# Index stage of a hybrid decoder layer: four heads to a turn, and the gathers of index keys in the stage before

### What is the reference?

```python
def indexer_topk(iq, iw, ik_all, q_pos, k_top):
    dots = jnp.einsum('bqhd,bld->bqhl', iq, ik_all) * IDX_DIM ** -0.5
    score = jnp.einsum('bqhl,bqh->bql', jax.nn.relu(dots), iw * IDX_HEADS ** -0.5)
    score = jnp.where(key_pos[None, None, :] <= q_pos[None, :, None], score, -jnp.inf)
    _, idx = lax.top_k(score, k_top)
    return idx
...
    # samples: the index keys come from pages of a cache
    past_ik = cache_idx_k[page_table].reshape(dbsz, past_len, IDX_DIM)
    ik_all = jnp.concatenate([past_ik, ik], axis=1)
```

### What was edited?

Index products: a turn covers four heads, one on each 32-row part, into four PSUM banks; two such groups of four banks alternate. One rectification by ScalarE covers four heads. The samples' turns get another order (`turns`) and share these groups of banks: the keys come in two turns of four halves, and the index keys in one. The index keys are gathered in the first projection, five gathers behind each tile. GpSimd gathers two halves of cached keys (32 indirect DMAs) where it gathered one, and the sync queue fetches one fewer. The weight split of the next stage comes behind the last query tile.

```diff
@@ stage_project_sparse
+            def gather_index_keys(first, last):
+                for i in range(first, min(last, 4 * NS)):
+                    b, j = i // 4, i % 4
+                    pool.indirect_dma_start(k.ikt[b][:, j * P:(j + 1) * P], None, ins["pool_ikt"],
+                                            bass.IndirectOffsetOnAxis(ap=ik_rows[:, b, j:j + 1], axis=0)).then_inc(ik_loaded, 16)
...
                 pool.tensor_copy(k.iw[:, n, :], pa[n % 2][:, 1056:1064]).then_inc(copied, 1)
+                gather_index_keys(5 * n, 5 * n + 5)
             pool.wait_ge(copied, NT)
+            pool.wait_ge(ik_loaded, 16 * 4 * NS)
@@ stage_index_scores
-    items = [(t, g, a, i) for t in range(2, NT) for g in range(2) for a in range(2) for i in range(len(chunks[t]))]
+    items = [(t, g, i) for t in range(2, NT) for g in range(2) for i in range(len(chunks[t]))]
...
+    turns = items_of(2) + items_of(3) + ["queries"] + items_of(4)[:2] + ["index"] + items_of(4)[2:] + ["own"] + items_of(5)[:2]
+    turns += ["sums"] + items_of(5)[2:] + ["keys0"] + items_of(6) + items_of(7) + ["keys1"]
+    places = [k.ps[:, 2048 * u:2048 * (u + 1)] for u in range(2)]
...
@@ sync queue
-            for dst, name in ((ik_page, "index_key_page"), (ik_part, "index_key_part"), (emask, "head_mask"), (wmask, "sum_mask"),
-                              (kt_page, "key_page"), (kt_part, "key_part")):
-                sp.dma_start(dst[:], ins[name]).then_inc(small_loaded, 16)
+            for dst, name in ((kt_page, "key_page"), (kt_part, "key_part")):
+                sp.dma_start(dst[:], ins[name]).then_inc(rows_loaded, 16)
+            for dst, name in ((emask, "head_mask"), (wmask, "sum_mask")):
+                sp.dma_start(dst[:], ins[name]).then_inc(masks_loaded, 16)
+            fetch_pages(k, sp, kt[3], 16 * 3, 0, 16, kt_loaded[3])
             clear_old(k, sp)
-            fetch_pages(k, sp, kt[3], 16 * 3, 0, 16, kt_loaded[3])
             fetch_pages(k, sp, kt[4], 16 * 4, 0, 16, kt_loaded[4])
-            sp.wait_ge(keys_done, EARLY_HALVES)
+            sp.wait_ge(keys_done, 1)
             sp.dma_start(k.w_b[0][:], ins["w_b"][0]).then_inc(w_loaded, 16)
             fetch_pages(k, sp, kt[5], 16 * 5, 0, 16, kt_loaded[5])
-            fetch_pages(k, sp, kt[7], 16 * 7, 0, 16, kt_loaded[7])
...
@@ TensorE
-                if n >= 3:
-                    pe.wait_ge(relu_done, 2 * (n - 2))
-                for r in range(2):
-                    quarter = slice(32 * (2 * a + r), 32 * (2 * a + r) + 32)
-                    last = nc.tensor.matmul(D2[n % 3][:, r * 512:r * 512 + w], k.iq_t[quarter, g, t * P:(t + 1) * P],
-                                            k.ik_t[quarter, c:c + w], start=True, stop=True)
+                for r in range(4):
+                    quarter = slice(32 * r, 32 * r + 32)
+                    last = nc.tensor.matmul(psum(what, r)[:, 0:w], k.iq_t[quarter, g, t * P:(t + 1) * P], k.ik_t[quarter, c:c + w],
+                                            start=True, stop=True)
                 last.then_inc(dots_done, 1)
...
+            def keys(which):
+                pe.wait_ge(queries_ready, 1)
+                for h in range(4 * which, 4 * which + 4):
+                    if h >= EARLY_HALVES:
+                        pe.wait_ge(kt_loaded[h], 16 * 16)
+                    out = place_of(f"keys{which}")[:, (h % 4) * 256:(h % 4 + 1) * 256]
...
+            for n, what in enumerate(turns):
+                if n >= 2:
+                    place_free(turns[n - 2])
...
@@ ScalarE
+            def rectify(what):
+                t, g, i = what
+                c, w = chunks[t][i]
+                act.wait_ge(dots_done, items.index(what) + 1)
+                if i == 0 and t >= 3:
+                    act.wait_ge(relu_used, heads.index((t - 1, g, 3)) + 1)
+                nc.scalar.activation(relu[g][:, :, c:c + w], place_of(what).rearrange("p (b c) -> p b c", b=4)[:, :, 0:w], ACT.Relu)\
+                    .then_inc(relu_done, 1)
...
+            act.wait_ge(w_loaded, 16)
+            act.wait_ge(relu_used, heads.index((NT - 1, 0, 3)) + 1)
+            for kk in range(KD):
                 nc.scalar.copy(k.w_b_hi0[:, kk, :], k.w_b[0][:, kk, :]).then_inc(w_high, 1)
@@ VectorE
-                if t == 3 and h == 0:
+                if t == 2 and h == 0:
                     prepare()
-                if t == 5 and h == 0:
+                if t == 3 and h == 3:
                     place()
-                if t == 6 and h == 0:
+                if t == 4 and h == 3:
                     weigh()
-                if t == NT - 1:
-                    rest(next(rests))
-                    if h == 5:
-                        dve.wait_ge(sum_done, 1)
-                        dve.tensor_copy(rows32[:], B7[0:32, :]).then_inc(sum_taken, 1)
+                if t == 5 and h == 3:
+                    take_sums()
+            for kk in range(KD):
+                dve.wait_ge(w_high, kk + 1)
+                dve.tensor_tensor(k.w_b_lo[0][:, kk, :], k.w_b[0][:, kk, :], k.w_b_hi0[:, kk, :].bitcast(F32), ALU.subtract)\
+                    .then_inc(w_rest_done, 1)
```

More of the change, by code:

```diff
@@ L373, in stage_project_sparse @@
     sb.off = here
+    k.early_at = sb.off
+    pieces = [nc.alloc_sbuf_tensor_at("index_keys_t0", [P, 4, 512], F32, offset=sb.offsets["s_a"]), sb("index_keys_t1", [P, 2, 512]),
+              nc.alloc_sbuf_tensor_at("index_keys_t2", [P, 2, 512], F32, offset=k.spare_at)]
+    k.ikt_first = pieces[0]
+    k.ikt = {b: pieces[p][:, i, :] for b, (p, i) in {0: (0, 0), 4: (0, 1), 1: (0, 2), 2: (0, 3), 3: (1, 0), 5: (1, 1), 6: (2, 0), 7: (2, 1)}.items()}
+    ik_rows = sb("index_key_rows", [P, NS, 4], I32)
+    ik_page, ik_part = sb("index_key_page", [P, NS, 4], I32), sb("index_key_part", [P, 1], I32)
+    assert sb.off <= k.pages_at, (sb.off, k.pages_at)
     S = k.semaphore
     x_loaded, pages_loaded, kt_loaded = k.xa_loaded, S("page_list_loaded"), S("keys_t_loaded_early")
+    ik_small, ik_rows_ready, ik_loaded = S("index_key_pages_loaded"), S("index_key_rows_ready"), k.pool_semaphore("index_keys_loaded")
     w_high, w_rest = S("wa_high"), S("wa_rest")
@@ L396, in _ @@
             sp.dma_start(k.xs_t[:], ins["xs_t"]).then_inc(k.const_sem, 16)
+            sp.dma_start(ik_page[:], ins["index_key_page"]).then_inc(ik_small, 16)
+            sp.dma_start(ik_part[:], ins["index_key_part"]).then_inc(ik_small, 16)
             sp.wait_ge(pages_loaded, 16)
@@ L558, in _ @@
             dve.tensor_tensor(k.hs[:], k.hs[:], k.mod_f[:, 0:KD, 0:NS], ALU.add).then_inc(hs_ready, 1)
+            dve.wait_ge(ik_small, 16 * 2)
+            dve.scalar_tensor_tensor(ik_rows[:].rearrange("p b j -> p (b j)"), ik_page[:].rearrange("p b j -> p (b j)"), float(ID),
+                                     ik_part[:].broadcast_to([P, NS * 4]), ALU.mult, ALU.add).then_inc(ik_rows_ready, 1)
             for n in range(NT):
@@ L597, in stage_index_scores @@
     sb.off = here
[L598 to L602, removed]
+    relu = [nc.alloc_sbuf_tensor_at("relu0", [P, 4, T], F32, offset=sb.offsets["w_b1"]), sb("relu1", [P, 4, T])]
+    kt.append(nc.alloc_sbuf_tensor_at("keys_t6", [P, NS, 256], F32, offset=sb.offsets["w_b1"] + 16 * T))
+    kt.append(sb("keys_t7", [P, NS, 256]))
+    k.xb_at = (sb.off + 1023) // 1024 * 1024
+    k.xb = [nc.alloc_sbuf_tensor_at(f"xb{u}", [P, KD, P], F32, offset=k.xb_at + 4 * D * u) for u in range(2)]
+    iq_rep = nc.alloc_sbuf_tensor_at("iq_rep", [NS, IH, 4, ID], F32, offset=k.xb_at)
+    sb.off = k.xb_at + 2 * 4 * D
+    iq_d = sb("iq_diag", [P, NS, 4, IH])
     q_z = sb("q_placed", [P, NS, 32])
@@ L610, in stage_index_scores @@
     own_sum, own_score = sb("own_sum", [NS, IH]), sb("own_score", [NS, 1])
[L611 to L614, removed]
+    kt_rows, kt_page, kt_part = sb("key_rows", [P, 32], I32), sb("key_page", [P, 32], I32), sb("key_part", [P, 1], I32)
+    assert sb.off <= k.early_at, (sb.off, k.early_at)
     S = k.semaphore
     dots_done, relu_done, relu_used, added = S("dots_done"), S("relu_done"), S("relu_used"), S("score_added")
[L618 to L622, removed]
+    rows_loaded, masks_loaded, runs_ready, kt_rows_ready = S("key_pages_loaded"), S("index_masks_loaded"), S("runs_ready"), S("kt_rows_ready")
+    kt_loaded = {h: S(f"keys_t_loaded{h}") for h in (3, 4, 5)}
+    kt_loaded.update({h: k.pool_semaphore(f"keys_t_gathered{h}") for h in (6, 7)})
     xb_loaded = S("xb_first_loaded")
@@ L633, in stage_index_scores, with items_of, place_of, psum @@
     chunks = {t: [(c, min(512, P * (t + 1) - c)) for c in range(0, P * (t + 1), 512)] for t in range(2, NT)}
-    items = [(t, g, a, i) for t in range(2, NT) for g in range(2) for a in range(2) for i in range(len(chunks[t]))]
-    heads = [(t, g, a, r) for t in range(2, NT) for g in range(2) for a in range(2) for r in range(2)]
-    pair_of = {x: n for n, x in enumerate(items)}
+    items = [(t, g, i) for t in range(2, NT) for g in range(2) for i in range(len(chunks[t]))]
```

(173 more changed lines are left out.)

15 lines of the change are left out of this document (8 added, 7 removed).

### What does the profiler show before the change?

The page is one execution under the profiler, slowest core; times in us unless marked ns, Lnnn a source line. Parts: engine busy times, 40 slices in busy tenths (PEclk is TensorE's granted clock), DMA queues, the critical chain, the costliest instruction groups (busy, mean ns, idle before and its releaser), DMA issues. The chain is left out here.

```text
span 1745.2 us, 26561 instructions
## 1 busy us (share of the span) xinstructions
PE 1463.9 (84%) x9116; PEld 1141.5 (65%) x9132; DVE 1113.5 (64%) x2264; ACT 697.7 (40%) x1380; POOL 223.8 (13%) x213
## 2 busy tenths in 40 slices
PE   5999797989979958888668999989954999999920
PEld 2887326778767834555568999978854776776710
DVE  3533656899898946687643323239766777777648
ACT  2211455565464424445161000032212566666534
POOL 0210642222222110000300000000001010010031
PEclk8998558999989969999889999999975999999965
DMA  9220346566555556603540110232106588962254
GB/s 361 64 82 13 89 154 250 180 221 233 201 176 206 173 202 220 168 1 73 218 163 34 55 44 33 81 137 92 67 22 260 211 309 348 347 235 101 84 187 165
DMA packets 81587, 273.01 MB, mean 156 GB/s; under 512 B 12923, under 2 KB 48668, under 8 KB 71116
## 3 DMA queue, kind: packets, MB, share of 16 engines
q1 hardware_dynamic: 65412, 174.11, 28.2%
q0 software_dynamic: 11328, 80.77, 13.5%
q10 hardware_dynamic: 4752, 16.91, 2.4%
HBM read 235.40 MB, written 80.34 MB: 181 GB/s over the span
## 5 line engine op out<-in xcount | busy, mean ns | idle before, releaser
L1207 DVE TENSOR_SCALAR_CACHE_REDUCE hits<-scores,search_ints 128x384 bf16<-128x384 f32 (+2 forms) x192 | 171.2, 941 | 1.3 <-DVE pb L110 0.2
L2763 DVE TENSOR_TENSOR w_moe_rest<-w_moe,w_moe_high 128x1024 fp32r<-128x1024 f32 x128 | 151.9, 1221 | 21.3 <-ACT w_moe_high L2691 17.4
L123 PE MATMUL ps<-h_high,w_mix_high 128*128 128x344 f32 x384 | 126.7, 330 | 19.9 <-DVE h_t_rest L2061 13.4
L2691 ACT CAST w_moe_high<-w_moe 128x1024 fp32r x128 | 131.6, 1046 | 15.3 <-PE ps L125 10.2
L124 PE MATMUL ps<-w_b_rest,hb_high 128*128 128x512 f32 (+1 forms) x384 | 131.4, 342 | 0.0
L2075 DVE TENSOR_TENSOR prod<-sig,ps 128x688 f32<-128x688 f32 x24 | 20.9, 871 | 164.6 <-ACT sig L2035 164.3
L124 PE MATMUL ps<-h_t_rest,w_mix_high 128*128 128x344 f32 x384 | 125.4, 327 | 0.0
L2608 POOL DMA_INDIRECT moe_rows<-h_rows,moe_tokens x32 | 30.8, 963 | 736.1 <-DVE moe_tokens L2755 735.8
L125 PE MATMUL ps<-h_high,w_mix_rest 128*128 128x344 f32 x384 | 125.0, 326 | 0.0
L2656 PE MATMUL ps<-w_moe,moe_hid_t 128*128 x256 | 115.1, 593 | 1.3 <-ACT moe_y L2710 1.3
L123 PE MATMUL ps<-w_moe_high,moe_rows_high 128*128 128x512 f32 x256 | 104.0, 406 | 0.0
(11 more groups left out here) (454 smaller groups left out, 3722.3 us busy)
## 6 DMA issues: line engine op xcount, KB each, us to landing
w_moe<-w_moe SPq DMA_DIRECT2D x16, 2048.0 KB, 8.6
win_s<-win POOLq DMA_DIRECT2D x16, 1279.4 KB, 6.7
w_ada_late<-w_ada_late SPq DMA_DIRECT2D x16, 1024.0 KB, 5.1
w_moe<-w_moe SPq DMA_DIRECT2D x16, 1024.0 KB, 8.2
slot_rows<-moe_y ACTq DMA_DIRECT2D x32, 512.0 KB, 6.7
xb<-x_tiles SPq DMA_DIRECT2D x24, 512.0 KB, 5.7
win_s<-win POOLq DMA_DIRECT2D x8, 1535.2 KB, 7.3
w_mix<-w_mix SPq DMA_DIRECT2D x8, 1408.0 KB, 6.2
```

The lines of the kernel that those rows point to most:

```text
L123: nc.tensor.matmul(out, w_high, x_high, start=start, stop=False)
L1207: ch.do(dve.tensor_scalar(hits[j % 2][:, 0:w], k.scores[:, k.score_off[j]:k.score_off[j] + w], level[:, j:j + 1].bitcast(F32), 0.0, ALU.is ...
L2691: nc.scalar.copy(w_hi[:, c, :], w[:, bass.ds(at + c * UW, UW)]).then_inc(hi_ready, 1)
L2763: dve.tensor_tensor(w_lo[:, c, :], w[:, bass.ds(at + c * UW, UW)], w_hi[:, c, :].bitcast(F32), ALU.subtract)\
```

### How long did it take before?

| | us |
|---|---|
| median of 3 runs | 1744.73 (1743.77 to 1751.81) |
| the profiled execution's own time | 1747.04 |
| its span | 1745.2 |
| TensorE matmul busy | 1463.9 (84%) |
| VectorE busy | 1113.5 (64%) |
| ScalarE busy | 697.7 (40%) |
| GpSimd busy | 223.8 (13%) |

### What happened to the run time?

New time over old: 0.9903, so faster.

The changed kernel takes 1731.5 us against 1749.1 us for the kernel before (medians of 10 runs each); the ratio is 0.9903, with a 95% interval from 0.9886 to 0.992. That is 17.6 us faster. The time lies in the forecast range of 1720 to 1741 us, 1.5 us above the predicted 1730.

What follows compares the result with a forecast made beforehand. TensorE was taken to bound the 95 us index stage, with VectorE the floor after the change: 3.4 + 57.5 + 8 + 6 + 4 = 79 us, about 15 us saved. Predicted 1730 us, range 1720 to 1741.

Steps and rivals of the forecast that it cites:

- Four products cost what two cost: Index stage, TensorE: four heads' products running together cost what two cost, so the products fall from about 50 to about 27 us.
- VectorE becomes the floor, with 57.5 us of work: Index stage: with TensorE's products shorter, VectorE's 57.5 us of work become the floor, starting 3.4 us into the stage.
- The first turn of keys starves VectorE for 8 us: Index stage: four halves of keys in one turn hold TensorE for 4 x 1.94 = 8 us, starving VectorE for about 8.
- The other turns cost 6 us and the casts 4: Index stage, VectorE's waits: index, own and sum turns about 6 us; last key turn with late pages delays weight casts about 4.
- The saving in the stage, about 15 us, goes through to the end: Index stage: 79 us against 95, about 15 us saved, all on the path, as every engine waits at the stage's end.
- The gathers hide in the projection: First projection: GpSimd's gathers, about 1.25 us each and 40 us in all, hide there, GpSimd being busy 20.26 of 135 us.
- All of the saving was put down to TensorE: Index stage, 95 us: TensorE was taken to bound, busy 77.06 us, with its products falling from about 50 to about 27 us.
- The strongest way to the other side was 1748 us, with two row parts at a time: Index stage: only two row parts run, TensorE keeps 77 us, four-bank turns serialize it, casts follow; 1748 us; slower given 0.05.

### Why the prediction came out right in total, and where its steps missed

The change made the kernel 17.6 us faster (1749.1 to 1731.5 us) because it shortened, together, the two chains that end the index stage; with either of them put back, the gain was gone.

The first chain is TensorE's products with ScalarE and VectorE behind them. In the kernel before, TensorE was busy without a gap from 220 to 250 us of the profile. In the changed kernel, with four 32-row parts running at once, its busy time in the stage fell from 77 to 45 us and the stage from 94.9 to 74.7 us. The changed kernel with only two parts allowed to overlap took 1748.65 us, 0.9993 of the kernel before. TensorE was busy for 72 us of its stage again, which took 89.1 us.

The second chain is the sync queue's page fetches, about 1.08 us each, with the last turn of keys and the weight casts behind the last page. The changed kernel with the last of the eight pieces of cached keys (half 7) put back on that queue took 1747.08 us, 0.999 of the kernel before: TensorE stood still for 14.3 us until the pages had landed, and the stage took 89.9 us. Of the 15.2 us that this stage lost, about 6 are by an estimate the place of the weight casts behind the last turn of keys, as they do not need half 7: the last transfer had landed by 257.5 us, VectorE had waited 16.8 us, and its 7.04 us of work on the casts lasted to 262.9, with the stage's end at 263.6. No run put the casts first. The order of turns belongs to this chain, since the weights and the last sixteen pages are issued only behind the first turn of keys; one query tile later for the samples' turns cost 12 us.

The kernel before without the transfers that the change moves, with two heads to a turn and zeros for the index keys, took 1750.35 us, 1.0002 of what it was (0.9971 to 1.0032). Its TensorE clock stayed at 0.50 to 268 us, almost to the end of the products, where the kernel before had 1.00 from 254 to 262 us. So transfers worth a microsecond or two there are not excluded: VectorE's next work came 2.50 us behind its last in the kernel before and 0.71 in the changed one. So:

| | two parts overlap | four parts overlap |
|---|---|---|
| half 7 fetched by the sync queue | 1749.1 us (the kernel before) | 1747.08 us |
| half 7 gathered by GpSimd | 1748.65 us | 1731.5 us (the change) |

The top left cell also has the old order of turns, one rectification to a head, and the gathers of index keys in the index stage; the other three have these as changed. In the profiles either change alone shortens the index stage, by 5.8 us (half 7 gathered, two parts) and 5.0 us (four parts, half 7 on the sync queue), and both together by 20.2. The 5 to 6 us did not reach the end, as the attention stages of those executions were longer.

The move of the index keys' gathers into the projection was not undone on its own. GpSimd's 32 gathers of cached keys in the changed kernel's index stage run from 177.0 to 221.5 us. With the 32 of index keys there as well, at about 1.25 us each, the last would end at about 261 us, behind the changed stage's end (an estimate). So the move is likely needed to give GpSimd the second half, but no run shows it.

Point by point:

- *Four products cost what two cost.* Nearly right. At the lower clock (0.50) a turn of four products of 512 keys took 2.09 us, and the four took 3.79 in two turns of two before. All index products together went from 55.9 to 26.0 us, where the forecast had about 50 to about 27. The Trainium skill ("TensorE: Matmul & The Clock Gate", "Why this matters for your kernels") tells to put small products on distinct row groups so that they run at the same time, and gives 3.07 times for four of them. The trace agrees in kind: four beside two pairs came to 3.79 / 2.09 = 1.81 times, and no run here has one product alone.
- *VectorE becomes the floor, with 57.5 us of work.* Right: 57.7 us. Its first score came at 177.1 us, 3.2 us into the stage; the forecast had 3.4.
- *The first turn of keys starves VectorE for 8 us.* This term was mis-sized. It was worked out from 1.94 us for one half of the keys, taken at the lower clock. In the changed kernel the granted clock was 1.00 there, the four halves took 3.66 us together, and VectorE waited 2.4 us behind them. In two other runs with four-part products, in which the clock was 0.50 at first, they took 4.5 us. The forecast carried the old stage's clock (0.55) over to the new stage, which had 0.73.
- *The other turns cost 6 us and the casts 4.* VectorE waited about 4.4 us for the own keys and around the sums (1.5 + 2.9), and 1.3 us for the casts. With 3.2 us to the first score and 57.7 us of work, the forecast's terms as measured come to 69.0 us, 10 below its 79. The stage took 74.7: the other 5.7 us are 0.7 us at the end and short gaps between VectorE's instructions, none over 0.5 us, for which the forecast had no term.
- *The saving in the stage, about 15 us, goes through to the end.* Neither its size nor the way: the stage gained 20.2 us, the kernel 17.6. In the profiles two attention stages further on are longer with the same work, 210.9 to 214.2 us and 36.7 to 39.8 us, at a lower granted clock (0.92 to 0.89 and 0.79 to 0.67). The base moved too: the forecast took about 15 us off the 1744.73 us of the first three runs, and ten runs gave 1749.1. A saving 3 us too small and a base 4.4 us too low nearly cancel; that the total came within 1.5 us is luck.
- *The gathers hide in the projection.* Right: GpSimd's busy time there went from 20.26 to 51.53 us, and TensorE's stayed at 130.27 of 135 us.
- *All of the saving was put down to TensorE.* This step was incomplete. The late pages were in the sum with 4 us for the casts, but not that the change without half 7 on another queue would gain only about 1 us (1748.42 us beside that run, to 1747.08). The Trainium skill ("Perfetto Trace Analysis", "DMA Optimizations") says that balancing transfers across the engines that can issue them may help where the generation of descriptors is the bottleneck, and not the actual DMA time. The trace agrees in kind: sixteen pages fewer on the sync queue cut its last stretch from 34.5 to 16.7 us, and while TensorE waited for the pages the DMA engines were busy for 0.21 of the time.
- *The strongest way to the other side was 1748 us, with two row parts at a time.* The run that allowed only two took 1748.65 us. Its stage was still 5.8 us shorter than before, though, where the forecast had it longer; the attention stages took that back. So the price came out, and not by the way it was worked out.

What stays open is why the clock in the attention stages differs. The samples' attention stage follows it roughly over six profiles: 36.5 and 36.7 us at 0.80 and 0.79, 37.3 and 39.3 both at 0.74, 39.8 and 41.2 at 0.67 and 0.68. The prompt's took 213.3 to 215.0 us in the five kernels other than the one before, among them the old index stage without its moved transfers (214.0 us). So the 210.9 us of the kernel before is the exception, and a longer one does not need the faster index stage. Each of these is one execution.

### What carries over to other kernels?

Before crediting a stage's gain to its full engine, follow the transfer queue's list to the stage's end as well: with a page every 1.08 us behind a late trigger, the queue can end the stage at the same time as the engine, and then neither repair pays alone. Look as well at what the program puts behind a late transfer without needing it, as it put the weight casts behind half 7 of the keys. A price read from rows at the lower TensorE clock may not hold in the changed kernel: four halves of the keys were priced at 8 us and took 3.66, at the clock of 1.00. Where a gain seems to have no single cause, put back each half on its own: two runs were enough here to show that both are needed.

### What did the runs show of the hardware?

TensorE's records filled 10.00 of 10 us in each stretch from 220 to 250 us of the kernel before, and its granted clock stayed at 0.50, the lower of its two levels. In the changed kernel it was busy 4.30 of 5 us and 5.71 of 9 us in the stretches from 210 to 224 us, with the clock at 1.00. The Trainium skill ("TensorE: Matmul & The Clock Gate", "What's actually happening") says that "the default state is throttled, and activity releases the throttle"; in these 30 us it was not released, although TensorE's records leave no gap. In the kernel before the clock was 1.00 from 254 to 262 us, behind the products for the index sums; in the kernel before without the moved transfers, with zeros for the index keys, it stayed at 0.50 from 254 to 268 us behind the same products, with TensorE busy for all of the 14 us. What released it was not isolated, but with two parts at a time the changed stage's clock was 0.58, and with four 0.73.

The sync queue issued 32 page fetches of 64 KB in 34.48 us, 1.08 us each, and with only such fetches under way the DMA engines were busy for 0.21 of the time.
